# Experts: the looped pair as the last round with its result kept on chip, a fifth expert of fixed place, and fifteen weight slabs ahead of the plan

**Profiler page.** The page is one execution under the profiler, slowest core; times in us unless marked ns, Lnnn a source line. Parts: engine busy times, 40 slices in busy tenths (PEclk is TensorE's granted clock), DMA queues, the critical chain, the costliest instruction groups (busy, mean ns, idle before and its releaser), DMA issues.

```text
span 1268.8 us, 14371 instructions
## 1 busy us (share of the span) xinstructions
PE 1169.7 (92%) x4993; PEld 614.1 (48%) x4993; DVE 721.2 (57%) x1551; ACT 384.4 (30%) x838; POOL 238.1 (19%) x316
## 2 busy tenths in 40 slices
PE   6999899999899998999768999999999989899963
PEld 3566564444565445433234556556666434643321
DVE  0599875424632896521148883568886778651115
ACT  1433543334000104111153543434655210511111
POOL 5533310000100100104027010022324110000501
PEclk9999899999999999999889999999999989999997
DMA  9775203383963772999686332244445698199974
GB/s 381 268 235 196 83 19 131 118 269 117 404 237 99 277 293 94 385 420 423 281 315 229 103 100 83 95 142 132 143 145 179 200 400 349 66 410 425 424 283 149
DMA packets 76615, 288.70 MB, mean 228 GB/s; under 512 B 7662, under 2 KB 19150, under 8 KB 62590
## 3 DMA queue, kind: packets, MB, share of 16 engines
q1 hardware_dynamic: 42128, 185.35, 38.3%
q0 software_dynamic: 16992, 64.77, 13.9%
q10 hardware_dynamic: 17424, 37.67, 8.4%
HBM read 259.33 MB, written 28.43 MB: 227 GB/s over the span
## 4 chain that ended last, share of the span: by engine, by line
PE 54%; DVE 19%; DMA 11%; issue 10%; ACT 5%; SPq 1%; POOL 0%; ACTq 0%; POOLq 0%; DVEq 0%
PE bank L640 12%; PE bank L829 6%; PE bank L660 6%; DVE arena L2102 6%; DMA ring<-in_moe_gu 5%; PE bank L1058 4%; DVE arena L2127 4%; PE bank L1239 3%; PE bank L849 3%; DVE arena L2696 2%; PE bank L1094 2%; DMA arena<-in_ada_wT 2%; PE bank L933 2%; PE bank L984 1%; PE bank L1026 1%
## 5 line engine op out<-in xcount | busy, mean ns | idle before, releaser
L640 PE MATMUL bank<-hT,ring 128*128 128x384 f32 x896 | 301.4, 496 | 12.0 <-ACT arena L1692 5.4
L640 PEld LDWEIGHTS bank<-hT,ring 128*128 128x128 f32 x896 | 171.9, 194 | 133.1 <-issue 14.4
L660 PE MATMUL bank<-ring,arena 128*128 128x512 f32 (+1 forms) x512 | 173.9, 606 | 1.0 <-DVE arena L2291 1.0
L2102 DVE SCALAR_TENSOR_TENSOR arena<-arena 128x1024 f32<-128x1024 f32 x106 | 142.7, 1346 | 20.4 <-DMA arena<-in_ada_wT 12.9
L2127 DVE SCALAR_TENSOR_TENSOR arena<-arena,par 128x388 f32<-128x388 f32 x160 | 108.3, 680 | 53.3 <-ACT arena L1692 48.3
L660 PEld LDWEIGHTS bank<-ring,arena 128*128 128x128 f32 (+1 forms) x512 | 72.2, 194 | 92.9 <-issue 88.3
L829 PE MATMUL bank<-arena,hT 128*64 128x512 f32 (+2 forms) x384 | 101.2, 605 | 0.9 <-issue 0.9
L1239 PE MATMUL bank<-hT,ring 128*128 128x384 f32 x256 | 96.9, 504 | 0.8 <-ACT arena L1692 0.8
L1492 POOL DMA_DIRECT2D arena<-in_ada_wT x74 | 39.6, 538 | 230.5 <-DVE arena L2102 223.2
L1619 POOL TENSOR_TENSOR arena<-arena 128x192 f32<-128x192 f32 x64 | 42.7, 697 | 209.0 <-PE bank L1272 154.1
L2768 DVE TENSOR_TENSOR arena<-arena 128x1024 f32<-128x1024 f32 x32 | 42.1, 1317 | 35.3 <-ACT arena L1992 35.3
(11 more groups left out here) (426 smaller groups left out, 1632.7 us busy)
## 6 DMA issues: line engine op xcount, KB each, us to landing
arena<-in_moe_gu SPq DMA_DIRECT2D x50, 1024.0 KB, 17.7
arena<-in_ada_wT POOLq DMA_DIRECT2D x74, 512.0 KB, 7.1
arena<-in_moe_dn SPq DMA_DIRECT2D x28, 1024.0 KB, 16.4
ring<-in_b_w_in SPq DMA_DIRECT2D x40, 512.0 KB, 3.5
ring<-in_a_w_in SPq DMA_DIRECT2D x32, 512.0 KB, 7.4
ring<-in_moe_gu SPq DMA_DIRECT2D x14, 1024.0 KB, 18.4
arena<-acs_rows ACTq DMA_DIRECT2D x32, 384.0 KB, 3.5
yg<-arena ACTq DMA_DIRECT2D x18, 512.0 KB, 8.0
```

Source lines behind the costliest of these rows:

```text
L640: last = mm(keys[j][1][:, 0:T], w[:, k, P * j:P * j + P], hT[:, 4 * half + k, :], start=half == 0 and k == 0, stop=half == 1 and k == 3, s ...
L660: last = mm(keys[t][1][p:p + tokens.shape[1], :], tokens, w[:, j, :], start=k == 0, stop=k == KE - 1, skip_group_check=True)
L2102: ins = ve.scalar_tensor_tensor(out=products, in0=column_slot(i), scalar=1.0, in1=rows[:, v, :], op0=ALU.mult, op1=ALU.mult, accum_out=mod ...
```

**Starting point.**

| what | us |
| --- | --- |
| time, median of 3 runs | 1267.18 (1265.31 to 1270.03) |
| the profiled execution's own time | 1271.69 |
| its span in the profile | 1268.8 |
| TensorE busy | 1169.7 (92%) |
| VectorE busy | 721.2 (57%) |
| ScalarE busy | 384.4 (30%) |
| GpSimd busy | 238.1 (19%) |

**Reference program.**

```python
def _hier_moe(h, w_rg, b_rg, w_re, b_re, w_gate, w_up, w_down):
    glog = (h @ w_rg + b_rg).astype(jnp.float32)
    gp, gi = lax.top_k(jax.nn.softmax(glog, axis=-1), 1)
    oh_g = jax.nn.one_hot(gi[..., 0], MOE_GROUPS, dtype=jnp.float32)
    elog = (jnp.einsum('bld,gde->blge', h, w_re) + b_re).astype(jnp.float32)
    elog_sel = jnp.einsum('blge,blg->ble', elog, oh_g)
    ev, ei = lax.top_k(elog_sel, TOP_K_E)
    ew = jax.nn.softmax(ev, axis=-1) * gp
    we = jnp.einsum('blk,blke->ble', ew, jax.nn.one_hot(ei, MOE_EXPERTS, dtype=jnp.float32))
    combine = (oh_g[..., None] * we[:, :, None, :]).astype(h.dtype)
    a = jax.nn.silu(jnp.einsum('bld,gedf->blgef', h, w_gate)) * jnp.einsum('bld,gedf->blgef', h, w_up)
    return jnp.einsum('blgef,gefd->bld', a * combine[..., None], w_down)
...
        fp = _hier_moe(xp * (1.0 + mp[4]) + mp[3], *wm)
        fs = _hier_moe(xs * (1.0 + ms[:, 4]) + ms[:, 3], *wm)
        xp = _layer_norm(ALPHA * xp + mp[5] * fp, ln_w[i, 1], ln_b[i, 1])
        xs = _layer_norm(ALPHA * xs + ms[:, 5] * fs, ln_w[i, 1], ln_b[i, 1])
```

**Modification.** The order of the weight slabs gets a fifth expert of fixed place (number 15), so that 15 slabs instead of 12 are issued ahead of the plan; 11 experts instead of 12 are ordered by their counts, and the units are put together anew. The planned last pair becomes the last round of the loop instead of the first. The loop's result is not stored to `yg` behind its round; each round begins with a store of the result before it (in the first round that of an earlier unit), and the last round's result stays in SBUF. It enters the weighted sum by six products with a turned matrix of weights (`m_wT`); tokens whose row lies there gather row 0 of `yg` with weight zero. The gathered rows `m_y` and the gate rows get places in ring slabs that are spent by then. The gathers no longer wait for the loop's result. The plan of the rounds, the diagonal weights and the gate rows move in between the units.

```diff
@@ -60,7 +60,7 @@
...
-FIXED = 4
+FIXED = 5
 FREE = NEXP - FIXED
 LOOPED = (NEXP - 2, NEXP - 1)
...
@@ -72,7 +72,8 @@
 MRING = 16
 MSLABS = 42
 OVER = 6
-STATIC = 12
+KEPT = (0, 1, 2, 3, NEXP - 1)
+STATIC = 15
...
@@ -316,30 +317,40 @@
...
+        m_round = region(MAXO // 2)[0]
+        m_more_rounds, m_shift = (region(1)[0] for _ in range(2))
+        m_sf, m_sq, m_sq2, m_last, m_kept = (v3(region(2 * NT)[0], 2) for _ in range(5))
+        m_wk = v3(region(2 * NT)[0], 2)
...
-        m_y = region(2 * NT * D, 0)[0].rearrange("p (i t c) -> p i t c", i=2, t=NT)
+        spent_at = lambda m: mring_at + (m % MRING + 3) % 12 * MSLAB
+        m_y = region(2 * NT * D, spent_at(34))[0].rearrange("p (i t c) -> p i t c", i=2, t=NT)
+        late_rows = v3(region(2 * D, spent_at(33))[0], 2)
+        m_w = v3(region(NT * P, spent_at(32))[0], NT)
+        m_w2 = v3(region(NT * P)[0], NT)
+        m_wT = v3(region(NT * P)[0], NT)
+        gate_row = lambda n: late_rows if n % 2 else g_rows
...
@@ -442,10 +453,10 @@
         UNITS = (
             ((0, 0, 64), (1, 64, 64)),
             ((2, 0, 64), (3, 64, 64)),
-            ((4, 0, 128),),
-            ((6, 96, 32), (5, 0, 32), (5, 32, 32), (5, 64, 32)),
-            ((6, 0, 64), (7, 64, 64)),
-            ((8, 0, 64), (9, 64, 64)),
+            ((4, 0, 64), (8, 64, 64)),
+            ((5, 0, 128),),
+            ((7, 96, 32), (6, 0, 32), (6, 32, 32), (6, 64, 32)),
+            ((7, 0, 64), (9, 64, 64)),
             ((10, 0, 64), (11, 64, 64)),
             ((12, 0, 64), (13, 64, 64)),
         )
@@ -459,17 +470,18 @@
         add_expert("gu", (0, 1))
         add_expert("gu", (2, 3))
         add_expert("dn", (0, 1, 2, 3))
+        add_expert("gu", (4,))
+        add_expert("dn", (4,))
         assert len(order) == STATIC
-        add_expert("gu", (4,))
+        add_expert("gu", (8,))
         add_expert("gu", (5,))
+        add_expert("dn", (8,))
         add_expert("gu", (6,))
-        add_expert("dn", (4,))
         add_expert("gu", (7,))
         add_expert("dn", (5, 6))
-        add_expert("gu", (8, 9))
-        add_expert("dn", (7,))
+        add_expert("gu", (9,))
         add_expert("gu", (10, 11))
-        add_expert("dn", (8, 9))
+        add_expert("dn", (7, 9))
         add_expert("gu", (12, 13))
         add_expert("dn", (10, 11))
         add_expert("dn", (12, 13))
@@ -806,6 +818,13 @@
...
 
+                def turn_weights():
+                    pe.wait_ge(sem("weighted"), 2 * l + 2)
+                    key, ps = claim(pe, "gr")
+                    for t in range(NT):
+                        last = nc.tensor.transpose(ps[:, P * t:P * t + P], m_w[:, t, :], ident[:, :])
+                    finish(last, key)
...
@@ -814,6 +833,8 @@
...
                         finish(last, key)
 
                 def gate_up(q):
@@ -862,7 +883,11 @@
...
-                    if q == 2:
+                    if q == 6:
+                        gate_rows(2 * l + 1, (0, 1))
+                    if q == 7:
+                        turn_weights()
+                    if q == 3:
...
@@ -871,6 +896,7 @@
...
+                gate_rows(2 * l + 1, (2, 3))
                 g, x0, x1, a, d0, d1 = loop_banks[l] = [(next_bank[0] + i) % 8 for i in range(6)]
                 pe.wait_ge(read("txA"), TURNED * (l + 1))
...
@@ -922,17 +948,23 @@
...
-                ring_banks[0], next_bank[0] = 5, 0
-                gate_rows(2 * l + 1)
+                ring_banks[0], next_bank[0] = 8, 0
+                pe.wait_ge(read("gr"), gr_no(2 * l + 1, 1) + 2)
+                keys = {}
                 for t in range(NT):
-                    pe.wait_ge(sem("weighted"), l + 1)
+                    for half in (0, 1):
+                        keys[t, half] = claim(pe, "mix")
+                        mm(keys[t, half][1][:, :], m_wT[:, t, :], m_o[:, 0, 512 * half:512 * half + 512], start=True, stop=False)
+                for t in range(NT):
+                    pe.wait_ge(sem("weighted"), 2 * l + 1)
                     pe.wait_ge(*rows_landed(l, t))
                     for half in (0, 1):
-                        key, ps = claim(pe, "mix")
+                        key, ps = keys[t, half]
                         for i in (0, 1):
                             last = mm(ps[:, :], w_diag[:, t, i, :], m_y[:, i, t, 512 * half:512 * half + 512],
-                                      start=i == 0, stop=i == 1)
+                                      start=False, stop=i == 1)
                         finish(last, key)
+                ring_banks[0], next_bank[0] = 5, 0
...
@@ -1336,7 +1368,7 @@
...
                 if place < FIXED:
-                    src = gu[l, place, :, half] if kind == "gu" else dn[l, place]
+                    src = gu[l, KEPT[place], :, half] if kind == "gu" else dn[l, KEPT[place]]
                 else:
...
@@ -1346,8 +1378,10 @@
...
                 L = f"_{l}"
+                at_place.clear()
+                for m in range(12, STATIC):
+                    weights(l, m)
                 sp.wait_ge(sem("planned"), 2 * l + 1)
-                at_place.clear()
                 for m in range(STATIC, MSLABS):
...
@@ -1573,6 +1607,7 @@
...
                 with pool.Fori(0, rounds) as p:
+                    pool.wait_ge(sem("over_pe" + L), p * 4 + 2)
                     pl.tensor_copy(tok_at[:, at:at + 1], tok_at[:, bass.ds(p + NPAIR + 1, 1)]).then_inc(sem("o_at" + L), 1)
                     pool.wait_ge(sem("o_at" + L), p + 1)
                     pl.tensor_tensor(out=m_seen, in0=ident[:, 0:1], in1=ident[:, 0:1], op=ALU.add)
@@ -1580,7 +1615,6 @@
                         out=m_xc[:, 0, :], out_offset=None, in_=htok[:, :],
                         in_offset=bass.IndirectOffsetOnAxis(tok_at[:, at:at + 1], 0),
                     ).then_inc(sem("ox_in" + L), 16)
-                    pool.wait_ge(sem("over_pe" + L), p * 4 + 2)
                 pool.wait_ge(sem("slots_ready"), l + 1)
                 pool.wait_ge(sem("x_new"), 6 * l + NT)
                 pool.wait_ge(sem("o_out" + L), rounds * 16 + 16)
@@ -1593,7 +1627,8 @@
                             out=m_y[:, i, t, :], out_offset=None, in_=yg[:, :],
                             in_offset=bass.IndirectOffsetOnAxis(slots[:, NT * i + t:NT * i + t + 1], 0),
                         ).then_inc(sem(f"pool_in{t}"), 16)
-
+                pool.wait_ge(sem("held_used" + L), rounds * OVER + OVER)
+                pl.tensor_tensor(out=m_spent, in0=ident[:, 0:1], in1=ident[:, 0:1], op=ALU.add)
...
@@ -1861,7 +1896,13 @@
...
+                    if q == 6:
+                        rows_kept(2 * l + 1, (0, 1))
+                    if q == 7:
+                        ps = await_bank(act, "gr", gr_no(2 * l + 1, 1) + 1)
+                        ac(m_wT.rearrange("p t c -> p (t c)"), ps[:, 0:T], ACT.Copy).then_inc(read("gr"), 1)
                 result(NPAIR - 1)
+                rows_kept(2 * l + 1, (2, 3))
 
...
@@ -1869,19 +1910,19 @@
...
                 with act.Fori(0, rounds) as p:
+                    act.dma_start(yg[bass.ds(p * P + NEXP * CAP, P), :], m_o[:, 0, :]).then_inc(sem("o_out" + L), 16)
                     act.wait_ge(sem("held_used" + L), p * OVER + (OVER + 4))
                     ac(m_sg[:, 0, :], banks[g][:, 0:FF], ACT.Silu).then_inc(sem("over_act" + L), 1)
-                    act.wait_ge(sem("over_pe" + L), p * 4 + 1)
+                    act.wait_ge(sem("over_pe" + L), p * 4 + 3)
                     ac(m_hg[:, 0, 0:512], banks[x0][:, :], ACT.Copy).then_inc(sem("over_act" + L), 1)
-                    act.wait_ge(sem("over_pe" + L), p * 4 + 3)
+                    act.wait_ge(sem("over_pe" + L), p * 4 + 5)
                     ac(m_aT, banks[a][:, 0:FF], ACT.Copy).then_inc(sem("over_act" + L), 1)
-                    act.wait_ge(sem("over_pe" + L), p * 4 + 4)
+                    act.wait_ge(sem("over_pe" + L), p * 4 + 6)
                     act.wait_ge(sem("m_out0"), 16 * (NPAIR // 2) * (l + 1))
-                    act.wait_ge(sem("o_out" + L), p * 16 + 16)
+                    act.wait_ge(sem("o_out" + L), p * 16 + 32)
                     ac(m_o[:, 0, 0:512], banks[d0][:, :], ACT.Copy).then_inc(sem("over_act" + L), 1)
                     act.wait_ge(sem("over_act" + L), p * 4 + 4)
                     act.wait_ge(sem("over_dve" + L), p * 3 + 3)
-                    act.dma_start(yg[bass.ds(p * P + NEXP * CAP, P), :], m_o[:, 0, :]).then_inc(sem("o_out" + L), 16)
...
@@ -2479,8 +2519,8 @@
...
                 for t in range(NT):
-                    select(t, 2 * CAP, m_p1[:, t, 2:FIXED], CAP).then_inc(sem("sel_ready"), 1)
-                link(ve.scalar_tensor_tensor(out=m_key, in0=m_cnt[:, FIXED:], scalar=1024.0, in1=m_e64[:, FIXED:],
+                    select(t, 2 * CAP, m_p1[:, t, 2:4], CAP).then_inc(sem("sel_ready"), 1)
+                link(ve.scalar_tensor_tensor(out=m_key, in0=m_cnt[:, 4:15], scalar=1024.0, in1=m_e64[:, 4:15],
                                              op0=ALU.mult, op1=ALU.add))
...
```

(134 more changed lines are left out.)

32 lines of the change are left out of this document (15 added, 17 removed).

**Forecast.** In the expert stages full DMA engines and gapless TensorE were taken to finish almost together. Gains of 7.7 and 10 us sum to 18 us, with a little more from a better clock: 1248 us, range 1238 to 1258.

**Outcome.** Run time went down by 1.3%.

The changed kernel takes 1251.11 us (median of 4 runs, 1250.19 to 1256.14) against 1268.29 us of the kernel before in the same comparison. The ratio is 0.9867, with a 95% interval of 0.9847 to 0.9887: 17 us less. The profiled execution has a span of 1249.9 us (1268.8 before); the profiled run of the kernel before took 1271.69 us, 3.4 us above that median, so the two profiles lie 18.9 us apart.

What follows compares the result with a forecast made beforehand.

Steps and rivals of the forecast that it cites:

- the larger part of the gain: Behind the loop: store and waiting gathers leave the 11.4 us path from the loop's last matmul to the weighted sum.
- The fifteen slabs ahead: Before the plan: about 3 MB, 7.5 us at 420 GB/s, moves into the empty stretch, removing the loop's 4.03 us wait.
- first stage's sum at 636.0 us: Start of the gathered rows' sum: 612.6 + 3.9 + 7.3 + 5.5 + 0.7 + 6.0 = 636.0 against 643.7.
- TensorE itself bounds the units: Expert units: beyond the removed 4.03 us wait TensorE is the limit, so the remaining 3 us are not gained.
- simply shift along with that stage's sum: Path behind the first expert stage: claimed to shift along with that stage, whose gain was put at 7.7 us.
- The second stage: Second expert stage: same build, 8.93 us of idle TensorE before its sum, and a shorter sum; gain 10 us.
- 1 to 2 us for the pause: Second stage's sum: took 12.54 us after TensorE stood idle; should be 1 to 2 us shorter without the pause.
- the added products: Weighted sum: six more products come, costing half of 11.96 us, so 6.0 us.
- The forecast of 18 us in all: Whole kernel: 7.7 us from the first stage and 10 us from the second, a sum of 18 us.

**Why the prediction was right, and where its sum was not.**

**The main cause is the store and the gathers that left the path behind the loop.** The prediction called this the larger part of the gain; net, it is all of it. With the whole change kept, but the loop's result stored once more and the gathers waiting for that store, the kernel took 1268.87 us, a ratio of 1.0001 (0.9985 to 1.0018) to the kernel before, while the change took 1251.11 us. TensorE's pause before the sum of the gathered rows came back with it, 4.55 us in the first stage and 7.47 us in the second, where the change has none. What else the change wins and what it adds offset each other. The forecast of 1248 us missed by 3 us.

**The fifteen slabs ahead bought nothing that the times can see.** The prediction moved 3 MB into the empty stretch before the plan and let them take away a 4 us wait for a slab in the loop. With the three slabs issued after the plan the kernel took 1252.18 us, the same within the measurement, and its loop waited for no slab either. The ring has 16 places: with 15 filled ahead, the next slab but one goes out only when the first unit's gate product gives up a place, at 518.35 us with the early slabs and at 517.10 us without. The loop's wait went because TensorE comes to the loop 7.6 us later (620.23 instead of 612.61 us); the slab it waited for was issued later than before, at 592.00 instead of 589.31 us.

**The units became longer, which the sum did not hold.** The prediction put the first stage's sum at 636.0 us; it began at 639.66. The missing 4 us are a new wait: the new order loads the down slab of place 7 in the order of the experts behind four slabs of gate and up that TensorE needs only after it. TensorE stood 2.68 us and then took 5.04 us for a product of 3.64 us. The other kernels with this order of loads waited there too, 1.3 to 4.0 us in each stage. With that slab loaded earlier the wait went, no later unit took it over, and the sum began 4.4 us earlier. So the sentence that TensorE itself bounds the units held for the order of loads before, where no unit waited for a slab, and not for the new one.

**The path behind the first stage does not simply shift along with that stage's sum.** The prediction let it do so, with a gain of 7.7 us at the sum. The sum gained 4.0 us, the mixer behind it 9.7 us. In the kernel before, the change and the three variants told of in this part, the mixer's first convolution begins 12.6 to 12.7 us after the last of VectorE's eight sums of modulation rows, and that one ends 22.4 to 23.1 us after the first of GpSimd's six products that scale the token rows; beside such a product a sum takes 3.25 us instead of 1.22. GpSimd starts when the norm's rows have landed, which like the modulation rows are loaded once the gathered rows are there. That landing came 10.8 us earlier with the change (639.2 instead of 650.0) and the convolution 9.7 us; with the store put back it came 8.0 us later than in the change and the convolution 7.1 us; with the one down slab loaded earlier the sum began 4.4 us earlier, the landing did not move, and the convolution stayed (694.42 and 694.37 us). The sum is not without weight: in the change TensorE's products behind it end at 684.74 us, just when the chain through VectorE lets ScalarE go on (684.83).

**The second stage** was forecast to gain 10 us. From its first gate product to the end it became 6.6 us shorter (18.9 less 12.3). The pause of 8.93 us before the sum went, and the sum took 10.46 us at a granted clock of 1.00 instead of 12.54 us at 0.84, so that term of the forecast (1 to 2 us for the pause) was about right; the added products took 5.4 us instead of 6.0. The missing 3.4 us are about the size of the same wait for the down slab, here 2.30 us and 1.45 us for the slower product: with that slab loaded earlier the stretch from the first gate product to the sum was 3.8 us shorter. That the forecast of 18 us in all came so close is partly luck: up to the second stage's first gate product 12.3 us were won instead of 7.7, behind it 6.6 instead of 10.

**What stays open:** from the mixer's first convolution to the second stage another 2.6 us were won. That stretch took 408.5 us before and 405.9 us after, but 407.2 to 408.7 us in three kernels that differ from the change only in the expert stages, so the 2.6 us are not put down to the change. VectorE's wait for a state store, 8.6 us before and 6.8 us after, varies there too (7.2 to 8.8 us in the other kernels).

**What to carry to other kernels.**

A result that is needed next and only by the same core need not go through DRAM, and what it saves is not its own store alone but every transfer that was issued behind it; look for what waits on the landing of that transfer, it may be a longer path than the product that reads it. Loads ahead of time end at a full ring: here, with 15 of 16 places filled, the queue stood until the first unit gave up a place, and the head start was gone. When units are put together anew, put the loads into the order of their first use again.

**What the runs showed of the hardware.**

VectorE's multiply-and-sum over 128x1024 floats in SBUF took 1.22 us alone and 3.25 us while GpSimd multiplied rows of the same size, whose own time rose from 2.35 to between 3.2 and 3.3 us; with GpSimd held back all eight took 1.23 us. Beside each other, one instruction of each engine was done every 3.28 us, a little less than both need one after the other (1.22 and 2.35 us). With GpSimd held back the slowdown moved to VectorE's next instructions, of 64x384 floats: 0.35 to 0.55 us alone, 2.15 to 2.58 us beside GpSimd, so each lost 1.6 to 2.1 us, small as it is. The Trainium skill, page "SBUF — State Buffer", section "Who interferes with whom", says that a VectorE instruction with two SBUF inputs contends with a GpSimd instruction that reads SBUF; this case's traces agree (1.22 against 3.25 us). So a small VectorE instruction loses more by it, relative to its size, than a large one, and moving GpSimd's work from the large ones to the small ones gained nothing here.
